# Loading windows of transposed x through two DMA queues instead of one

**Profile.** The page is one execution under the profiler, slowest core; times in us unless marked ns, Lnnn a source line. Parts: engine busy times, 40 slices in busy tenths (PEclk is TensorE's granted clock), DMA queues, the critical chain, the costliest instruction groups (busy, mean ns, idle before and its releaser), DMA issues.

```text
span 2131.6 us, 44448 instructions; the slowest of 8 cores (2102.8 to 2131.6 us)
## 1 busy us (share of the span) xinstructions
PE 1742.9 (82%) x14352; PEld 1074.6 (50%) x14352; DVE 1301.7 (61%) x2014; ACT 1182.3 (55%) x2190; POOL 503.1 (24%) x592
## 2 busy tenths in 40 slices
PE   3886787876887968988489897777777999999997
PEld 2663554644555636665266664444443445444443
DVE  4653575563564645655357566788875677776763
ACT  5553676763775756777467776888786111111110
POOL 1223123232133131331222312333322111111111
PEclk9998998997999989999799999999998999999999
DMA  8797867997669985799857997899866587777755
GB/s 215 205 223 192 178 166 188 155 194 171 148 146 169 182 202 168 159 184 199 166 153 168 190 184 175 153 179 180 169 159 173 162 221 233 209 209 201 195 172 179
DMA packets 135007, 387.67 MB, mean 182 GB/s; under 512 B 15600, under 2 KB 87808, under 8 KB 130912
## 3 DMA queue, kind: packets, MB, share of 16 engines
q10 hardware_dynamic: 5680, 178.06, 37.2%
q1 hardware_dynamic: 97024, 119.95, 20.7%
q0 software_dynamic: 32080, 86.82, 20.4%
HBM read 360.08 MB, written 230.06 MB: 277 GB/s over the span
## 4 chain that ended last, share of the span: by engine, by line
PE 54%; ACT 13%; issue 10%; DMA 8%; DVE 8%; another core or an unknown queue 3%; ACTq 2%; POOL 1%; DVEq 0%; SPq 0%; POOLq 0%
PE ps L1188 17%; PE ps L1300 10%; PE ps L1185 7%; PE ps L1319 5%; PE ps L1247 4%; PE ps L1332 4%; DMA scr_ab<-ra 3%; PE ps L1227 3%; ACT expt L1454 2%; PE ps L1199 2%; ACT nl L1439 2%; DVE pt L1633 2%; ACT nl L1435 2%; DMA xT<-scr_x 1%
## 5 line engine op out<-in xcount | busy, mean ns | idle before, releaser
L1188 PE MATMUL ps<-xT,rw 128*128 128x512 bf16 x2368 | 627.9, 399 | 91.8 <-DMA xT<-scr_x 80.5
L1633 DVE TENSOR_TENSOR pt<-expt,mask 128x512 bf16<-128x512 f32 x512 | 397.7, 793 | 176.1 <-ACT expt L1454 163.5
L1188 PEld LDWEIGHTS ps<-xT,rw 128*128 128x128 bf16 x2368 | 234.2, 104 | 333.5 <-issue 141.5
L1454 ACT ACTIVATE expt<-ps 128x512 f32<-128x512 f32 x512 | 297.1, 603 | 39.7 <-PE ps L1227 24.9
L1435 ACT ACTIVATE nl<-ps,epsS 128x512 f32<-128x512 f32 x257 | 176.2, 686 | 200.0 <-PE ps L1199 194.2
L1406 ACT ACTIVATE sq<-ps 128x512 bf16<-128x512 f32 x257 | 151.4, 589 | 173.4 <-PE ps L1188 172.4
L1185 PE MATMUL ps<-rw,xT 128*128 128x128 bf16 x3328 | 219.8, 223 | 15.2 <-issue 6.9
L1185 PEld LDWEIGHTS ps<-rw,xT 128*128 128x128 bf16 x3328 | 207.2, 119 | 25.1 <-issue 18.5
L1247 PE MATMUL ps<-pt,rd 128*128 128x128 bf16 (+1 forms) x1280 | 181.5, 272 | 46.6 <-DVE tt L1646 27.3
L1849 POOL COPY ra<-sq 64x512 bf16<-64x512 bf16 x64 | 65.7, 1026 | 618.0 <-DVE sq L1593 508.3
L1227 PE MATMUL ps<-ra,rd 128*128 128x128 bf16 (+1 forms) x1280 | 152.8, 236 | 29.4 <-ACT expt L1454 12.9
(11 more groups left out here) (174 smaller groups left out, 2585.0 us busy)
## 6 DMA issues: line engine op xcount, KB each, us to landing
xT<-scr_x SPq DMA_DIRECT2D x40, 1024.0 KB, 13.3
sa<-ca ACTq DMA_DIRECT2D x32, 1020.0 KB, 11.2
ra<-ca POOLq DMA_DIRECT2D x48, 512.0 KB, 7.2
rw<-win POOLq DMA_DIRECT2D x72, 256.0 KB, 17.1
rb<-x SPq DMA_DIRECT2D x32, 512.0 KB, 6.5
rb<-xh SPq DMA_DIRECT2D x16, 512.0 KB, 8.6
scr_x<-xT POOLq DMA_DIRECT2D x8, 1024.0 KB, 9.8
scr_ab<-ra SPq DMA_DIRECT2D x64, 128.0 KB, 6.6
```

The lines of the kernel that those rows point to most:

```text
L1188: ins = pe.matmul(bank[:, 0:u.ncols], lhsT=wt[:, n, :], rhs=rhs, start=(n == 0), stop=(n == 7))
L1454: act.activation(out=EXPT[u.t % 3][:, :], in_=PS[3 + u.st][:, :], func=AF.Exp, scale=0.125).then_inc(s_exp, 1)
L1633: dve.tensor_tensor(out=PT[u.t % 4][:, :].rearrange("p (a c) -> p a c", c=256), in0=EXPT[u.t % 3][:, :].rearrange("p (a c) -> p a c", c=25 ...
```

**Starting point.**

- time, median of 3 runs: 2132.72 us (2130.44 to 2146.25)
- profiled execution: 2133.18 us
- its span, slowest core (core 5): 2131.6 us
- spans of the eight cores: 2102.8 to 2131.6 us
- TensorE busy: 1742.9 us (82%)
- VectorE / ScalarE / Pool busy: 61% / 55% / 24%
- SyncE's DMA queue (q1): 119.95 MB, 20.7% of the 16 engines' span
- Pool's DMA queue (q0, software): 86.82 MB, 20.4%
- ScalarE's DMA queue (q10): 178.06 MB, 37.2%
- x load (`xT<-scr_x`), 40 of 1024 KB: 13.3 us from issue to landing, median; 6.2 to 56.3
- weight load (`rw<-win`), 72 of 256 KB: 17.1 us, median

**Computes.**

```python
h = rms_norm(x, norm_gain)                                # D = 1024 features
parts = split(einsum("ntd,de->nte", h, w_in))             # q, k, v of all heads, z, gates
# mixer A: 3 groups x 8 heads, (window, dilation) = (128,1), (512,4), (2048,16)
o, lse = banded_attention(stride(q), stride(k), stride(v), ...)
# mixer B: 8 query heads, 2 kv heads, window 128, a sink per head
a = merged_o_a * silu(z_a);  b = o_b * silu(z_b)
mixed = sigmoid(g_a) * (a @ w_branch_a) + sigmoid(g_b) * (b @ w_branch_b)
y = x + mixed @ w_out
# decoding: new keys/values appended to each cache, and the shifted caches are outputs
```

**Modification.** Each load of a 512-token window is cut in two along the feature blocks. SyncE's queue issues blocks 0 to 3 and signals `d_xt`; Pool's queue issues blocks 4 to 7 and signals a new semaphore `d_xp`. Both queues wait for the same three conditions, now in a helper `x_free`, and the projections and gates wait for both semaphores before their first matmul.

```diff
+    d_xp = sems("dxp", 4)
...
+    def x_free(q, u):
+        old = u.pre_fill
+        q.wait_ge(d_scrx[u.gw % 4], 16 * (u.gw // 4 + 1))
+        if old.stored is not None:
+            q.wait_ge(d_scrx[old.stored % 4], 16 * (old.stored // 4 + 1))
+        if old.last.kind == "gate":
+            q.wait_ge(s_gate, old.last.g + 1)
+        else:
+            q.wait_ge(s_proj, old.last.p + 1)
...
                         q.wait_ge(d_xt[f.w], 16 * f.loads)
+                        q.wait_ge(d_xp[f.w], 16 * f.loads)
...
                     q.wait_ge(d_xt[u.w], 16 * u.fills[0].loads)
+                    q.wait_ge(d_xp[u.w], 16 * u.fills[0].loads)
...
+            elif what == "post" and u.kind == "xtl":
+                x_free(q, u)
+                pool.dma_start(out=xT[:, 4:8, 512 * u.w:512 * u.w + 512], in_=scr_x[u.gw][:, 4:8, :]).then_inc(d_xp[u.w], 16)
...
             elif what == "post" and u.kind == "xtl":
-                old = u.pre_fill
-                q.wait_ge(d_scrx[u.gw % 4], 16 * (u.gw // 4 + 1))
-                if old.stored is not None:
-                    q.wait_ge(d_scrx[old.stored % 4], 16 * (old.stored // 4 + 1))
-                if old.last.kind == "gate":
-                    q.wait_ge(s_gate, old.last.g + 1)
-                else:
-                    q.wait_ge(s_proj, old.last.p + 1)
-                sp.dma_start(out=xT[:, :, 512 * u.w:512 * u.w + 512], in_=scr_x[u.gw]).then_inc(d_xt[u.w], 16)
+                x_free(q, u)
+                sp.dma_start(out=xT[:, 0:4, 512 * u.w:512 * u.w + 512], in_=scr_x[u.gw][:, 0:4, :]).then_inc(d_xt[u.w], 16)
```

**After the run.** The kernel now needs 1.0% more time.

| | before | after |
|---|---|---|
| time, median | 2135.32 us (11 runs) | 2154.53 us (11 runs) |
| ratio to before | | 1.0104, 95% interval 1.0076 to 1.0132 |
| profiled execution, its own time | 2133.18 us | 2145.23 us |
| span, slowest core | 2131.6 us (core 5) | 2143.7 us (core 3) |
| wait of TensorE for x, mean of the eight cores | 68.4 us | 69.8 us |

The kernel became slower by 1%, where 32 us less were forecast. The medians are over all executions; the ratio compares only those in the chip's faster state. The first row answers to the earlier trace rows: the waits of TensorE on the slowest core after (us in total, times, longest).

What follows compares the result with a forecast made beforehand. TensorE was taken to bound the dilated-attention stage, multiplying nearly without a break except when x was late. Saving 57 us, less 15 us for weights and 10 us given back, made -32 us: 2101 us, range 2072 to 2138.

Steps and rivals of the forecast that it cites:

- where the waits are: Dilated-attention stage, slowest core: TensorE waited 80.5 us for x in four waits, three of them (69.9 us) behind halo loads.
- at its old rate, 35 to 40 us instead of 62: Column change, SyncE's queue: 2.75 MB instead of 4.25 MB before the third x load lands, at an unchanged rate.
- a reserve of a third: Waits behind halo loads: only two thirds of their 69.9 us counted as saved, since the rate would not quite hold.
- the 57 us counted as saved: TensorE's waits for x: two thirds of three waits (69.9 us) plus all of the fourth (10.5 us).
- the give-back: Charges against the saving: 15 us for new weight waits, 10 us for VectorE, ScalarE and a lower TensorE clock.
- 15 us were charged for later weights: Pool's queue: 1.5 MB of x halves ahead of weight loads delay them, costing 15 us in new TensorE waits.
- the rival named in the prediction: Pool's queue: slower halves, weights 15 us later at each of three column changes, about 2145 us; no chance of its own.
- 10 us were charged for VectorE, ScalarE and a lower TensorE clock: Once TensorE's gaps close, these three together give back 10 us of the saving.

**Why the prediction was wrong.**

**Main cause.** When each x load is shared between the queues of SyncE and Pool, both halves must land before TensorE starts, and SyncE's half landed no earlier than the whole load had: at the second column change the third load had landed at 765.5 us before and 765.7 after (means of the eight cores). Of the 69.8 us that TensorE waited for x after the change, 65 ended with SyncE's half. The 16 DMA engines were already 98% busy at each of the three column changes, about half of it with the cache copies of ScalarE's queue (46 to 54%). Pool's halves went first: that of the third load landed 30 to 38 us before SyncE's, though it was given out at most 15 us earlier. Meanwhile the rate of SyncE's queue fell from 71 to 50 GB/s (second change, 690 to 765 us), and the twelve stores ahead of its x loads took 47 us to give out instead of 28. With only the first 28 of the 40 loads shared the kernel was slower by 0.69% (interval 0.28% to 1.10%). The rest is at the end: Pool's closing DRAIN took 9.3 us instead of 3.3, 0.3% of the time. With only the last 12 loads shared it did so too; the time alone, a ratio of 1.0023, does not show it clear of noise. That contention makes the middle part is shown by leaving out 176 of the 177 cache copies: then TensorE waited for x in neither kernel, and the split cost 5.9 us, the DRAIN alone.

**Right in part: where the waits are.** The prediction put the waits for x (80.5 us on the slowest core) behind the halo loads in SyncE's queue. Moving x out of that queue altogether did help: with whole loads through Pool TensorE waited 48 us for x, against 61 with both halves through SyncE on the same chip, and the ratio to before was 0.9938. But most of the wait stayed and passed to the fourth load, which now stood behind four weight loads of 256 KB in Pool's queue.

**Wrong, the step that carried the sum: "at its old rate, 35 to 40 us instead of 62".** It took SyncE's 79 GB/s as its own, so that fewer bytes meant less time, with a reserve of a third. The rate was what the full engines left to it. Bytes moved to another queue of the same engines still had to pass before TensorE could start, and the rate fell with the bytes. From SyncE's first x issue to the landing of the third it took 59 to 74 us at the three changes (58 to 76 before; means of the cores), not 35 to 40; at the third change, the one the forecast was worked out for, 62 us against 58. Of the 57 us counted as saved nothing was seen: the mean wait was 68.4 us before and 69.8 after. The Trainium skill, "DMA: Bandwidth & Descriptors", section "Issuing engines are not separate DMA queues", says that transfers started by ScalarE, SyncE or Pool run on the same 16 DMA engines and interleave. The trace agrees: in the stretch from 690 to 765 us SyncE's queue lost 21 GB/s and Pool's gained 20.

**Not in the prediction: when each queue gives out its half.** In the order of the program both halves stand at one place, and the prediction has no term for SyncE coming to it late. At the second column change Pool gave out its first three halves at 669, 692 and 712 us and SyncE at 707, 711 and 726 (means of the cores). SyncE was held in the issue of stores: 84 of them took 206 us of a core before, 271 after, and 40 without the cache copies. So SyncE started its x loads 14 us later than before at this change, 8 us later at the first and 1 us at the third. That Pool's halves hold up the stores shows on one chip: with the first 28 loads shared the 84 issues took 274 us of a core, with all those loads through SyncE 180 and 200. In what order the engines served the two queues, and so how the half of one held up the stores of the other, is only argued.

**Wrong: the size and place of the give-back.** 15 us were charged for later weights; the wait for weights was 9.9 us before and 8.6 after. So the rival named in the prediction, late weights behind slow Pool halves (2145 us), came near the time measured, 2154.53 us, by luck: weights were not later and Pool's halves landed sooner than SyncE's, and 15 us at each of three changes do not add up to 2145 us either. 10 us were charged for VectorE, ScalarE and a lower TensorE clock once the gaps close. The gaps did not close, so no run shows that term as a sum; without the cache copies, where the waits for x are gone, the granted clock was 0.96 against 0.94, higher and not lower. What was given back stood in no row the prediction read: 6.0 us in Pool's DRAIN, and idle time that no semaphore explains ("issue"), 28.8 us against 24.5.

**Open.** Waits for x and "issue" together account for 9.5 us of the 10 us by which the middle part ends later with the first 28 loads shared. The timed difference there was 0.69% of 2123 us, 14.6 us, within an interval of 6 to 23; a further part in the slowest core beyond the mean of the cores is neither shown nor excluded. In the profiled executions of the kernels before and after, the mean of the cores grew by 11.0 us, 5.2 before Pool's DRAIN begins and 5.8 in it. Open are also what the DRAIN does in its 9.3 us, and how much of the cost is the 17 us per DMA engine by which the packets of a half take longer in Pool's queue than in SyncE's (measured over 40 halves, without the cache copies).

**What to carry to other kernels.**

Before moving a transfer to another queue, look at the share of the DMA engines in that stretch: if they are full, the rate of one queue is not its own. Here fewer bytes helped (6% without the cache copies), and so did having whole x loads given out earlier, by a queue with fewer stores ahead of them (0.6%). A buffer filled from two queues is ready with the later half, so ask where each issuing engine stands in its program at that time, and what the early half takes away from the other. Where one queue is held up, moving the whole load (0.9938 here) is another matter than sharing it (1.0104).

**What the runs showed of the hardware.**

- Pool's closing DRAIN is 3.3 us (on single cores up to 5.4) where no x load of the last stages went through its queue (40 unshared loads, or the first 28 of 40 shared), 9.3 us where the last 12 or all 40 halves did, and 7.8 us where all 40 went whole. After the change it ended some 7 us after SyncE had seen every output land, and the kernel waits for it.
- The same half of x, 4 KB in each partition's row of the scratch, is 512 packets in SyncE's queue and 144 in Pool's, and the packets of 40 such halves took 60 and 77 us of each DMA engine (without the cache copies). In one stretch of 75 us Pool's halves landed in a median of 17.6 us and SyncE's in 39.2. The Trainium skill, "DMA: Bandwidth & Descriptors", section "Queues, rings and completion order", states that each DMA engine goes round its queues packet by packet. The order of landing fits it, but no run here kept the place in the queue and changed the packets alone.
- TensorE's idle time put down to "issue" was 24.5 us a core before and 1.5 us without the cache copies, so it too goes away when the DMA engines are not full. That it is the loading of instructions is only argued, from the small instruction queues (q8 and q14) in the list of DMA queues.
- An instruction of SyncE that only issues a 64 KB store took 0.44 us without the cache copies, and with full DMA engines 0.76 us before and 1.14 us after (medians, mean of the cores), single ones up to 34 us.
- The cache copies cost more than the waits for x show: without 176 of them the kernel before took 2004.53 us, 6% less, and TensorE's idle time fell by 105 us a core, 68 of them waits for x.
